# A hybrid decoder layer: VectorE takes the fourth and fifth row tiles ahead of low parts in the prologue

### What is the reference?

```python
def rmsnorm(x, g):
    xf = x.astype(jnp.float32)
    y = xf * lax.rsqrt(jnp.mean(xf * xf, axis=-1, keepdims=True) + RMS_EPS)
    return (y * g.astype(jnp.float32)).astype(x.dtype)
...
    h = jnp.concatenate([meta, x], axis=1)      # 16 meta tokens, 512 tokens; 1024 features
...
    h = h + mixer_block(rmsnorm(h, g_mix[l]), ...)   # z = u @ w_in, w_in is 1024 x 8192
    h = h + moe_block(rmsnorm(h, g_ffn[l]), ...)     # top 4 of 32 experts
```

### What does the change do?

Two calls in VectorE's list move up. `turned(3)`, the fourth row tile (row tile 2), goes ahead of the low parts of the second and third tiles. `turned(4)`, the fifth (row tile 3), goes ahead of the low part of the fourth. No other engine's list is touched, and no call is added or taken away.

```diff
             u_low(0)
             turned(2)
             inverse_root(4)
+            turned(3)
             u_low(1)
             u_low(2)
             mixer_low(0, 0)
-            turned(3)
+            turned(4)
             u_low(3)
-            turned(4)
             u_low(4)
             for n in range(1, MW):
                 mixer_low(n, n)
```

### What does the profiler show before the change?

How to read it: one execution, slowest core, us unless ns; L and a number is a source line. 1 busy time by engine, 2 the same in 40 slices (tenths; PEclk the granted TensorE clock), 3 DMA queues, 4 the chain that set the end, 5 groups by cost and what they waited for, 6 DMA issues and landing times.

```text
span 1820.4 us, 26674 instructions
## 1 busy us (share of the span) xinstructions
PE 1776.7 (98%) x9208; PEld 1496.4 (82%) x9208; DVE 1575.4 (87%) x1492; ACT 1155.6 (63%) x893; POOL 189.8 (10%) x172
## 2 busy tenths in 40 slices
PE   6999999999999989999999999999999999999996
PEld 6899998998768868788888888888888888888884
DVE  5898898988976378999999999999999999999994
ACT  5435555355553165777777777777777777777773
POOL 2000000000000010221111121121111112112000
PEclk9999999999999999999999999999999999999997
DMA  4222222222135259999999999999999999999973
GB/s 132 86 70 71 79 81 69 69 77 74 47 120 181 104 206 352 400 392 403 396 391 400 377 387 387 373 388 382 374 374 381 389 367 381 391 367 381 383 265 111
DMA packets 170386, 485.07 MB, mean 266 GB/s; under 512 B 12215, under 2 KB 94135, under 8 KB 137518
## 3 DMA queue, kind: packets, MB, share of 16 engines
q1 hardware_dynamic: 162606, 461.52, 66.7%
q0 software_dynamic: 7744, 23.08, 5.6%
HBM read 469.88 MB, written 18.87 MB: 268 GB/s over the span
## 4 chain that ended last, share of the span: by engine, by line
PE 88%; DVE 6%; DMA 3%; ACT 1%; issue 1%; SPq 0%; ACTq 0%; DVEq 0%; POOLq 0%
PE ps L914 18%; PE ps L610 18%; PE ps L916 18%; PE ps L915 18%; PE ps L571 3%; PE ps L748 2%; PE ps L638 2%; PE ps L929 2%; DMA raw_weights<-in_w_down_dram 1%; PE ps L813 1%; DVE mixer_weights_lo L1431 1%; PE ps L815 1%; PE ps L814 1%; PE ps L1002 1%; DVE conv_out_fm L1533 1%
## 5 line engine op out<-in xcount | busy, mean ns | idle before, releaser
L1837 DVE TENSOR_TENSOR weights_lo<-raw_weights,weights_hi 128x2048 fp32r<-128x2048 f32 x384 | 870.4, 2288 | 85.7 <-ACT weights_hi L1251 81.9
L1251 ACT ACTIVATE weights_hi<-raw_weights 128x2048 fp32r<-128x2048 f32 x384 | 733.7, 1918 | 238.2 <-PE ps L916 212.2
L914 PE MATMUL ps<-weights_hi,expert_rows_t_hi 128*128 128x512 f32 x1024 | 403.2, 394 | 5.4 <-DVE expert_rows_t_lo L1843 3.0
L916 PE MATMUL ps<-weights_hi,expert_rows_t_lo 128*128 128x512 f32 x1024 | 400.3, 391 | 0.0
L915 PE MATMUL ps<-weights_lo,expert_rows_t_hi 128*128 128x512 f32 x1024 | 400.2, 391 | 0.0
L914 PEld LDWEIGHTS ps<-weights_hi,expert_rows_t_hi 128*128 128x128 f32 x1024 | 193.3, 189 | 46.2 <-issue 3.6
L916 PEld LDWEIGHTS ps<-weights_hi,expert_rows_t_lo 128*128 128x128 f32 x1024 | 193.1, 189 | 40.4
L915 PEld LDWEIGHTS ps<-weights_lo,expert_rows_t_hi 128*128 128x128 f32 x1024 | 193.3, 189 | 39.2
L610 PE MATMUL ps<-u_hi,mixer_weights_hi 128*128 128x264 f32 (+1 forms) x752 | 206.8, 329 | 2.8 <-DVE q_fm L1464 2.0
L914 PE MATMUL ps<-weights_hi,hidden_t_hi 128*128 128x512 f32 x512 | 202.3, 395 | 2.4 <-DVE hidden_t_lo L1843 2.3
L610 PE MATMUL ps<-u_lo,mixer_weights_hi 128*128 128x264 f32 (+1 forms) x752 | 201.9, 322 | 0.0
(11 more groups left out here) (299 smaller groups left out, 2107.0 us busy)
## 6 DMA issues: line engine op xcount, KB each, us to landing
raw_weights<-in_w_gate_up_dram SPq DMA_DIRECT2D x256, 1024.0 KB, 9.1
raw_weights<-in_w_down_dram SPq DMA_DIRECT2D x128, 1024.0 KB, 8.9
mixer_weights<-in_w_in_dram SPq DMA_DIRECT2D x64, 512.0 KB, 4.1
mixer_weights<-in_w_conv_out_dram SPq DMA_DIRECT2D x8, 512.0 KB, 4.5
w_o_half<-in_w_o_dram SPq DMA_DIRECT2D x2, 2048.0 KB, 10.4
mixer_weights<-in_w_rnn_out_dram SPq DMA_DIRECT2D x7, 512.0 KB, 4.7
x_sb<-in_x_dram SPq DMA_DIRECT2D x4, 512.0 KB, 5.4
h_tm<-in_x_dram SPq DMA_DIRECT2D x1, 2048.0 KB, 16.4
```

The lines of the kernel that those rows point to most:

```text
L914: mm(out, lhsT=hi[:, k, :], rhs=w_hi[:, s % SPL, w], start=start, stop=False)
L916: return mm(out, lhsT=lo[:, k, :], rhs=w_hi[:, s % SPL, w], start=False, stop=stop)
L1251: A(w_hi[:, s % SPL, :], raw[s % RAW][:], ACT.Copy).then_inc(sem("hi_done"), 1)
L1837: TT(w_lo[s % RAW][:], raw[s % RAW][:], w_hi[:, s % SPL, :].bitcast(F32), ALU.subtract).then_inc(sem("lo_done"), 1)
```

### How long did it take before?

| what | before |
|---|---|
| time, median of 3 runs | 1825.62 us (1823.47 to 1828.5) |
| the profiled execution's own time | 1822.19 us |
| its span | 1820.4 us |
| mean granted TensorE clock | 0.991 |
| TensorE busy | 1776.7 us, 98% of the span |
| VectorE busy | 1575.4 us, 87% |
| ScalarE busy | 1155.6 us, 63% |
| chain that ended last, TensorE's share | 88% |

### What was expected?

TensorE, busy 98% of the span, was taken as the bound, with only its prologue wait to win: 2.71 - 0.2 gives 2.5 us, and 1825.6 - 2.5 gives 1823.1 us, between 1819.8 and 1826.4.

### What happened to the run time?

New time over old: 0.9978, so close to no change.

| what | before | after |
|---|---|---|
| time, median of 20 runs each | 1824.55 us (1821.76 to 1828.50) | 1821.75 us (1815.73 to 1824.36) |
| ratio after to before | | 0.9978, 95% interval 0.9971 to 0.9985 |
| the profiled execution's own time | 1822.19 us | 1823.66 us |
| its span | 1820.4 us | 1821.9 us |
| mean granted TensorE clock of it | 0.991 | 0.990 |

The change makes the kernel faster: by 2.8 us from median to median, by 4.0 us (2.7 to 5.3) from the ratio, which is 0.0022 of 1824.55 (the two means differ by 3.8 us). Executions of one kernel are spread over several microseconds, so the gain is known no better than that. The forecast was 2.5 us.

The account below looks back on a forecast made before the run.

Parts of the forecast that it names:

- the wait bounds the prologue, and that it would vanish: First unit: TensorE stands still 2.71 us for the fifth tile's low part; ready at 24.5, the wait is gone.
- the first half would start 0.2 us later: First unit on TensorE: its first half starts at about 21.0 instead of 20.81, after the weights' low part at 20.95.
- the first half would end at 25.25: First unit on TensorE: first half ends at 25.25, against about 25.07 before, after the fifth low part is ready at 24.5.
- the gain is 2.71 - 0.2 = 2.5 us: Prologue: the vanished wait of 2.71 us less the 0.2 us later start gives 2.5 us, or 0.14%.
- a microsecond won there stays to the end: After the first unit: TensorE is busy 98% of the span, so time won earlier survives microsecond for microsecond.
- The half that might have been given back in the first head: First head: half of the gain could be lost if a later wait is fixed by something that does not move.
- The way to a slower end, a lower clock behind 500 us: 1320 us stretch at clock 0.99: one hundredth less costs about 13 us, giving about 1836; slower by over 0.3%: chance 0.03.

### Why was the prediction right on the path and low on the size?

The main cause of the measured gain is that TensorE no longer waits in the middle of its first unit for the fifth tile's low part. With the wait went the fall of TensorE's clock that mostly came behind it. Four traces of the kernel before show waits of 2.71, 2.18, 2.09 and 3.08 us (mean 2.5). In three of the four the granted clock then fell to 0.50, and the second half of the unit took 4.57, 4.56 and 4.33 us instead of 3.02, a mean of 4.1 over the four; with the change, in two traces, it took 2.9. The second half started at 27.7 in the mean before and at 25.0 with the change. So 2.6 us come from the earlier start and 1.2 us from the quicker second half. The second unit started at 30.80, 32.09, 32.27 and 32.00 us, mean 31.8; with the change at 28.47 and 27.43, mean 27.95. That is 3.8 us, beside a measured gain of 4.0 us (2.7 to 5.3) in one comparison and 2.9 us (1.3 to 4.6) in a second.

- **That the wait bounds the prologue, and that it would vanish:** right. The forecast had the fifth tile's low part ready at 24.5 and the second unit's weights by 25.7, ahead of need; the low part was ready at 24.2, the wait was gone, and no new one took its place.
- **That the first half would start 0.2 us later:** this did not happen. It started at 20.76 against 20.81, since VectorE fitted the second and third tiles' low parts in before the first weights' low part without delaying it; the two took 1.42 us, not the 1.53 counted.
- **That the first half would end at 25.25:** it ended at 25.5. The 264-column matmuls come every 0.22 us at first and every 0.12 us later; before, the quicker pace began at about 23.0, in this trace of after at 24.4. The two small errors nearly cancel: 2.3 us to the second unit in this pair of traces, against 2.5 forecast. That is luck, since the moment of the quicker pace is scatter: in the second trace with the change it began at 22.4, and the first half ended at 24.5.
- **That the gain is 2.71 - 0.2 = 2.5 us:** this is the term that was sized too low. It lies just below the interval of the first comparison (2.7 to 5.3 us) and within that of the second (1.3 to 4.6), so the times alone do not refute it; the traces put the gain at 3.8 us. The time forecast, 1823.1 us, is near the 1821.75 measured; it started from the median of three runs, 1825.6, where twenty gave 1824.55. The sum took the wait from one trace and gave it the price of its own length. It left out the fall of the clock behind the wait, which that one trace did not have. With the wait put back by needless multiplies of VectorE, in the new order, the gain was gone (ratio 1.0000, 0.9989 to 1.0011), and the clock fell after a wait of 1.88 us. In that trace the second unit started at 32.08, near the mean of before, 31.8. With the wait of before filled by 16 needless matmuls, the second half started at 27.78 as in the first trace of before, the clock did not fall, and the kernel was still 2.6 us faster (0.9 to 4.2). Over all eleven traces of the seven kernels, the clock fell in this place in five of the six with a wait of 1.88 us or more, and in none of the five with 0.83 us or less.
- **That a microsecond won there stays to the end:** right. Between the means of the four traces before and the two with the change, the lead was 3.8 us at the second unit, 3.9 at 475 us and still 3.8 at 640 us, behind the 63 further units of the projection and the mix. With the wait stretched to 5.40 us the second unit started 3.9 us later than the mean of before, TensorE was 3.9 us behind at 646 us, and the kernel was 5.1 us slower (3.3 to 6.9). The half that might have been given back in the first head was not.
- **The way to a slower end, a lower clock behind 500 us:** it did not come, but its small kin did. In the profiled execution of after, a stretch at 0.50 between 643 and 649 us turned a lead of 2.1 us at 638 us into a lag of 1.1 us at the first expert matmul. It stands in three of the four traces of before too. The median times, not the profiled pair, decide here.

The two moves are not worth a share each. With only the fourth tile moved up the kernel had a ratio of 0.9984 to before, with only the fifth 0.9987, with both 0.9984 in the same comparison. In either the fifth low part is done at 25.4, about when the first half ends (24.5 to 25.8 in the traces of the changed orders). Where the first half ends late, anything sooner buys nothing more. Where it ends early, the second move still buys something: with only the fifth tile moved a wait of 0.76 us was left in the trace, and with both moved one trace had its second half under way at 24.5. The times are too scattered to show so small a difference.

The Trainium skill, page TensorE: Matmul & The Clock Gate, section "What's actually happening", says that a hardware block "sets K/N based on how busy the PE has been recently", where K/N is the share of the clock's pulses that it lets through and PE is TensorE, and knows two rates only. The traces agree: the matmuls come at one of two paces, 0.22 or 0.12 us for 264 columns, and in the prologue the granted clock of 0.50 stands behind waits. By the same section the monitor runs free of the kernel's start; this would account for one trace of four without the fall, but no run here isolates it.

What stays open: filling the wait brought 2.6 us, while the fall that it is to prevent cost 1.1 us on average in four traces. In its one trace the second unit started at 30.83, 1.0 us ahead of the mean of before. A further 0.8 us had been won by 449 us on the first trace of before, where ScalarE began on one block of weights of the first head at 46.88 instead of 48.59. And TensorE had no wait between 522 and 531 us for the low part of a block of weights, a wait of 0.79 to 1.53 us in each of the other ten traces. By 640 us it was 3.0 us ahead of the mean of before, so that two thirds of the lead in this trace came from behind the first unit. Whether this belongs to the matmuls added or to chance in the transfers of weights was not tried. The interval does not ask for more than 0.9 us. That the fall costs time is shown by the length of the second half in the traces; that filling the wait gains by preventing it is shown only in part.

### What carries over to other kernels?

Price a wait of TensorE at its length plus what its clock does in the next few microseconds, and take both from several traces: here the trace that the forecast rested on showed 2.3 us where the mean was 3.8. When two calls are moved to meet one deadline, work out when each alone meets it; here either alone brought most or all of the gain. A difference of a few microseconds between two profiled executions can have the wrong sign, so look for stretches at a granted clock of 0.50 before reading it. A run that is compared with a kernel whose own traces differ is compared with their mean, not with one of them.

### What did the runs show of the hardware that was not expected?

Waits of TensorE as short as 1.9 to 3.1 us, in a prologue where it had been idle for 2.1 to 2.3 us and for 1.4 us before, were followed by a granted clock of 0.50 in four of five traces (waits of 1.88, 2.09, 2.18 and 3.08 us), and a wait of 2.71 us was not. The kernel with 16 matmuls more in its wait was 2.6 us faster (0.9 to 4.2). In all traces the granted clock is given as 1.00 from 20 to 24 us, though the first matmuls there come every 0.22 us, the pace that later goes with 0.50; in that stretch the spacing tells the rate and the column does not. The moment at which the quicker pace began lay between 22.2 and 25.2 us in eleven traces whose first unit started at 20.5 to 20.9.
